# Expert weights scaled into diagonal matrices on VectorE instead of ScalarE, in two of three gather stages

## The edit

In "l0" and "l1" (not `halved`) ScalarE no longer does the two multiplications by the softmax weight and the two diagonals of a pair. VectorE does two instructions in their place, each of which scales the identity by the gelu and by the softmax weight at once. They stand in VectorE's order ahead of the dot of the next step, and the first waits for ScalarE's gelu of the pair. Stage "c" keeps its code.

```diff
@@ experts_act
-                if st in e.diag:
+                if e.halved and st in e.diag:
                     weigh_act(a, e, e.diag[st])
@@ before dot_dve
+        def diag_dve(v, e, g):
+            v.wait_ge(v.last, ("gelu2", e.key, g))
+            for x in (2 * g, 2 * g + 1):
+                v.wait_ge(("sum", e.key, e.ago[x]) if x in e.ago else None)
+                v.eng.tensor_scalar(e.dg(x), ident, DT[x // 128][:, x % 128:x % 128 + 1], gw_at(x // 16, x % 16, 1),
+                                    ALU.mult, ALU.mult).then_inc(*v.done("dg", e.key, x))
@@ experts_dve
                 if e.due is not None:
                     finish_dve(v, e, e.due)
                     e.due = None
+                if st in e.diag and not e.halved:
+                    diag_dve(v, e, e.diag[st])
                 for x in e.sum.get(st, ()):
                     if e.on_dve(x):
                         sum_dve(v, e, x)
```

## What the kernel has to compute

```python
def peer(h, w_q, subkeys, u, v):
        ...
        q = (xb @ w_q).reshape(PEER_BLOCK, PEER_HEADS, 2, PEER_DHALF)
        s = jnp.einsum('thpd,hpkd->thpk', q, subkeys).astype(jnp.float32)
        s1, i1 = lax.top_k(s[:, :, 0], PEER_TOPK)
        s2, i2 = lax.top_k(s[:, :, 1], PEER_TOPK)
        ...
        top, pos = lax.top_k(cand, PEER_TOPK)
        idx = jnp.take_along_axis(cidx, pos, axis=-1)
        g = jax.nn.softmax(top, axis=-1)
        ue, ve = u[idx], v[idx]
        act = jax.nn.gelu(jnp.einsum('td,thkd->thk', xb, ue).astype(jnp.float32), approximate=False)
        return jnp.einsum('thk,thkd->td', (g * act).astype(xb.dtype), ve)
```

## The kernel as it stood

| | |
|---|---|
| time, median of 3 runs (lowest to highest) | 3683.41 us (3679.93 to 3686.66) |
| the profiled execution: time, span | 3683.41 us, 3682.1 us |
| busy: TensorE, VectorE, ScalarE, GpSimd | 2995.2, 2312.6, 1139.3, 953.4 us |
| mean granted TensorE clock | 0.925 |
| chain that ended last: the gathers, TensorE L2133, VectorE L2173 | 25%, 7%, 7% of the span |
| VectorE's waits for gathered rows from 3120 to 3300 us | 7.1 us |
| the same in 3450 to 3650 us | 102.4 us |

### One profiled run, no edit

One profiled execution on the slowest core, in us unless ns is written; L12 is line 12 of the kernel. 1 busy time (PEld: TensorE's weight loads), 2 busy tenths in 40 slices (PEclk: granted clock), 3 DMA queues, 4 the chain that ended last, 5 costly groups with the idle time before them and its releaser, 6 DMA issues.

```text
span 3682.1 us, 29463 instructions
## 1 busy us (share of the span) xinstructions
PE 2995.2 (81%) x8793; PEld 1566.2 (43%) x8793; DVE 2312.6 (63%) x4860; ACT 1139.3 (31%) x2905; POOL 953.4 (26%) x842
## 2 busy tenths in 40 slices
PE   6898978689989688987888787777798888777776
PEld 1244437366533346834447332222244463233222
DVE  2346638699768757865764998544412459985444
ACT  1112122323322342312542444333312224443333
POOL 0000000222222113323322444434200015444332
PEclk7899978799999888998989999999989899999999
DMA  6666822599979658996865999999821159999997
GB/s 230 221 218 215 282 82 83 209 392 344 355 284 395 245 213 310 416 409 258 301 239 193 375 421 421 421 422 421 361 95 57 57 217 377 421 421 422 421 421 328
DMA packets 212976, 1102.26 MB, mean 299 GB/s; under 512 B 25076, under 2 KB 25408, under 8 KB 114512
## 3 DMA queue, kind: packets, MB, share of 16 engines
q0 software_dynamic: 114512, 818.87, 55.2%
q1 hardware_dynamic: 97168, 280.91, 21.2%
q10 hardware_dynamic: 1136, 0.61, 0.1%
HBM read 1099.18 MB, written 1.05 MB: 299 GB/s over the span
## 4 chain that ended last, share of the span: by engine, by line
PE 37%; DMA 28%; DVE 24%; ACT 5%; issue 4%; POOL 1%; SPq 0%; ACTq 0%; DVEq 0%; POOLq 0%
DMA AR<-in_uv,AR 25%; PE PS L776 10%; PE PS L2133 7%; DVE AR L2173 7%; PE PS L1077 3%; PE PS L2051 3%; PE PS L466 2%; DVE AR L349 2%; PE PS L1090 1%; PE PS L1565 1%; DMA AR<-in_w_in 1%; DVE AR L2168 1%; PE PS L595 1%; PE PS L758 1%; PE PS L386 1%
## 5 line engine op out<-in xcount | busy, mean ns | idle before, releaser
L2133 PE MATMUL PS<-AR 128*128 128x512 f32 x2456 | 1197.9, 633 | 375.8 <-ACT AR L2160 370.9
L2223 POOL DMA_INDIRECT AR<-in_uv,AR x768 | 878.1, 1143 | 1626.6 <-PE PS L2133 1049.3
L2173 DVE CUSTOM_DVE_ANT_0 AR<-AR 128x1024 f32<-128x1024 f32 x768 | 937.2, 1222 | 509.0 <-DMA AR<-in_uv,AR 506.8
L2133 PEld LDWEIGHTS PS<-AR 128*128 128x128 f32 x2456 | 468.0, 199 | 1057.5 <-ACT AR L2160 567.6
L776 PE MATMUL PS<-AR 128*128 128x512 f32 (+4 forms) x1176 | 503.5, 580 | 26.8 <-DMA AR<-in_w_in 11.6
L2145 ACT ACTIVATE AR<-AR 128x2 f32<-128x2 f32 x384 | 78.1, 203 | 1153.7 <-DVE AR L2173 1152.8
L776 PEld LDWEIGHTS PS<-AR 128*128 128x128 f32 x1176 | 221.0, 201 | 286.4 <-issue 247.2
L1077 PE MATMUL PS<-AR 128*128 128x256 f32 x1408 | 316.0, 383 | 2.0 <-DMA AR<-in_w_up_act 1.6
L1077 PEld LDWEIGHTS PS<-AR 128*128 128x128 f32 x1408 | 268.7, 192 | 61.4 <-issue 18.4
L349 DVE SCALAR_TENSOR_TENSOR AR<-AR,CC 128x512 f32<-128x512 f32 x280 | 212.9, 760 | 71.0 <-DMA AR<-in_w_mod 36.0
L2160 ACT ACTIVATE AR<-C,AR 128x128 f32<-128x128 f32 x614 | 246.5, 401 | 20.3
(11 more groups left out here) (225 smaller groups left out, 2490.0 us busy)
## 6 DMA issues: line engine op xcount, KB each, us to landing
AR<-in_w_ada SPq DMA_DIRECT2D x160, 256.0 KB, 6.2
AR<-in_w_in SPq DMA_DIRECT2D x56, 512.0 KB, 5.3
AR<-in_w_mod SPq DMA_DIRECT2D x48, 512.0 KB, 4.9
AR<-in_w_mod SPq DMA_DIRECT2D x96, 256.0 KB, 4.5
AR<-in_peer_w_q SPq DMA_DIRECT2D x48, 512.0 KB, 3.3
AR<-in_w_up_act SPq DMA_DIRECT2D x44, 512.0 KB, 9.0
AR<-in_w_up_lin SPq DMA_DIRECT2D x44, 512.0 KB, 8.6
AR<-in_w_down SPq DMA_DIRECT2D x44, 512.0 KB, 9.3
```

What stands on the lines that cost most here:

```text
L2133: ins = pe.eng.matmul(acc[i][hh], e.dg(x), e.buf(x)[:, 1024 + 512 * hh:1536 + 512 * hh], start=(x == e.on[False][i][0]), stop=(x == e.on[F ...
L2173: v.eng.tensor_tensor_reduce(e.buf(x)[:, 0:1024], e.buf(x)[:, 0:1024], norm2(e).H[e.tiles[x // 128]], 1.0, 0.0, ALU.mult, ALU.add, DT[x // ...
L2223: g.eng.indirect_dma_start(e.buf(x), None, D["uv"][e.l], bass.IndirectOffsetOnAxis(ap=idx_at(x // 16, x % 16, 1), axis=0)).then_inc(*land. ...
```

## On the chip

The kernel now needs 0.99% more time.

The changed kernel takes 3716.33 us (3713.74 to 3718.95, 4 runs) against 3683.05 us: ratio 1.0099, 95% interval 1.0085 to 1.0114, slower by 33 us. The profiled execution has a span of 3713.3 us.

A forecast was written before the change was run, and what follows sets the result against it. The gather queue (2.49 us a row) was to bound the latent stages, except the first 108 rows, where VectorE needs 2.70. Two stages at 11 us each make 22 us, less 1 us at the tails: 3703 us, range 3685 to 3715.

The forecast's parts named there:

- where it acts: Two latent expert stages: gather queue bounds from about row 109; in the first 108 rows VectorE is about 90% busy.
- the four ScalarE operations of a pair: Latent stages, between gelu and TensorE: they lie behind eleven row buffers and end nothing, except at each stage's tail.
- each tail: End of each latent stage: taking away the ScalarE operations gains about 0.5 us, 1 us for both stages.
- VectorE's time a row: First 108 rows of a latent stage: about 2.70 us a row against the queue's 2.49, 292 us for 108 rows.
- The scalings: VectorE, each pair: two 128x128 scalings of 287 ns each, some 0.27 to 0.3 us a row.
- The waits behind table reloads: VectorE waiting for the gelu where ScalarE reloads its table: about 0.6 us for each of 12 heads, 0.06 us a row.
- The base: VectorE's need before the change, first 108 rows: about 2.37 us a row, only 0.12 under the queue's 2.49.
- how much the buffers give back: Selection's end: gathers about 8 rows ahead, row 116 lands 11 us later than before; nothing won back in the rest.
- The other side: Selection part: scalings overlap neighbours, cost only 0.2 us a row, VectorE stays near 2.58 us, buffers absorb the lag; 3682 us.

## Review

### Why the direction was right and the size too small

**Main cause.** In each of the two latent stages VectorE does the dots and, for the first 108 rows, three selection instructions a row. With the scalings added it needs 2.71 us a row, which is more than the 2.49 us in which the gather queue delivers one, so the queue runs half empty (a gather lands 8.9 us after its issue instead of 18.6, at 384 to 391 GB/s instead of 421). In the two stages of the trace that costs 40.0 us; the median time of the whole kernel rose by 33 us. Three runs show it. With the scalings on VectorE for the other 148 rows of each stage alone, the stages took 631.1 and 630.1 us, as before (629.6 and 630.2). With two selection instructions a row instead of three and all scalings on VectorE, they took 631.4 us each. And the old kernel with as many idle extra scalings of the same size in the first 108 rows took 643.9 us a stage, 28.0 us more in the two. That is VectorE's time alone. Of the other 12 us some 9 went, and with them the waits for ScalarE's gelu, when the scalings were placed one step later. The last 3 no run separates.

**Right: where it acts.** The prediction said that from row 109 on the queue bounds the stage, so that more work on VectorE costs nothing there. VectorE's busy time rose from 48.9 to 61.8 us in the 100 us from 3400 us on, and the gathers kept their pace, 422 GB/s after 421.

**Right: the four ScalarE operations of a pair give nothing when taken away.** ScalarE's busy time fell by 356 us (1139.3 to 783.1), and no stage got shorter, not even where only the 148 rows behind the selection were moved (631.1 and 630.1 us). The time from the last dot to the end of the span went from 17.3 to 16.9 us, 0.4 us where about 0.5 was forecast for each tail.

**Right in the sum, off in its terms: VectorE's time a row.** Forecast 2.70 us, measured 2.707; 292 us for 108 rows, measured 292.4. The scalings were put at 0.27 to 0.30 us and take 0.30. The waits behind table reloads were put at 12 a stage of 0.6 us; there are five of 0.9 us in 96 rows, 0.05 us a row instead of 0.06. The base was put at 2.37 us a row, from all 108 rows less 7 us of waits for data; the rows after the 54th, which do wait, raise it. In the first 54 rows, which do not wait, a row took 2.34 us before and 2.71 after. So the change adds some 0.37 us and not 0.33, VectorE had 0.15 us a row to spare and not 0.12, and the two small errors cancelled by luck. The Trainium skill, "VectorE: DVE Perf Modes", section "Mode 2×_2P — use both read ports for one tensor", says that a float32 `tensor_scalar` can run at twice the rate of a `tensor_tensor`. By that page the scaling is a cheap form; this case's rows agree: from 128 to 512 columns a `tensor_scalar` grows from 287 to 492 ns, 0.53 ns a column, a `tensor_tensor` from 256 to 512 columns from 425 to 692 ns, 1.04 ns a column. It is cheap and still too dear here, at 0.30 us a row against the 0.15 to spare.

**Wrong: how much the buffers give back.** The prediction took it that, when the selection ends, the gathers stand about 8 rows ahead of VectorE and row 116 lands at once, so that 29 us of lag shrink to 11. Eight are issued ahead, but a gather takes 8.9 us to land, 3.3 rows of 2.7 us, and only four of the eight have landed. Row 116 lands 7.9 us after the dot of row 108 starts and not 2.5, which is 17.5 us later than before and not 11. VectorE, freed from the selection, goes from row 108 to row 120 in 19.7 us, 1.65 us a row, and from row 122 on it waits for data again: 12 rows, each (2.49 - 1.65) us faster than the queue, win back 10 us. So the two stages lose 20.7 and 19.3 us and not 11 each, together 40 us and not 22.

**Luck in the total.** The time of 3716.33 us lies just beyond the range of 3685 to 3715 us. 40 us of stages on top of the kernel before would have been near 3723. The part ahead of the stages came out 8.4 us shorter in the profiled execution, in code that is the same. The forecast of 3703 us was itself 21 us on top of the profiled span of 3682.1 us; on top of the time of 3683.41 us it would have been 3704.

**The other side.** The opposite case, in which the scalings cost 0.2 us a row and the buffers take up the lag, fails at its first term: the scalings take 0.30 us a row. Its idea holds where the pace is low enough: with two selection instructions a row the change cost 5.3 us.

**Ruled out.** One rival is that waiting for the gelu is the main cost. With the scalings placed one step later the waits went from 6.0 to 1.8 us in 260 us, a row took 2.645 us, and the two stages still lost 31 of the 40 us. Another is that scalings on VectorE disturb the gathers or hold the row buffers longer, whatever else VectorE does. With 148 of 256 rows scaled there, or all of them beside two selection instructions a row, the two stages together lost 1.3 and 3.0 us.

**Open.** The code ahead of the first latent stage is the same in all kernels, yet its end lies anywhere from 2023.6 to 2040.5 us in the traces. The run with scalings on VectorE only after row 107 has stages as before and is still 10.6 us slower (ratio 1.0018 to 1.0040); the excess in its trace lies outside the stages, and its cause was not found. With the changed kernel run again on another chip, the first latent stage began at 2032.2 us, as before (2032.1), the two stages took 38.1 us more and the median was 35.6 us above. All 17 runs on record of the changed kernel have a median of 3719.8 us (3713.7 to 3734.6). So the 33 us may lie at the low end of what the change costs.

### What to carry to other kernels

Ask for each stretch by how much the engine that receives the work is faster than what bounds the stretch, not how busy it is over the span: 63% over the span and 49% in the second half of the stage hid a stretch with 0.15 us of slack in 2.49. Buffers that are ahead by issue are not ahead by data: take the time that a transfer needs to land off the lead before counting on it to absorb a lag. If work must move to a nearly full engine, thin out what shares the stretch with it; the selection at two instructions a row instead of three took the cost from 33 to 5 us.

### What the runs showed of the hardware

- Two neighbouring 128x128 float32 scalings with two scalar operands each take 0.60 us together on VectorE, and a pair that waits for no other engine adds 0.64 us to its time: with extra scalings in the old kernel the first 54 rows took 2.66 us each, against 2.34.
- A ScalarE result of 0.20 us costs VectorE 0.39 us of idle time from the end of its own dot to the scaling that waits for it, where nothing lies between, as in the rows behind the selection (at 3355.17 us, for one).
- A table load of 1.28 us ahead of the gelu stands behind the wait for the dot (ScalarE sat idle for 3.90 us before it), so it adds itself to that hand-over: 0.87 us of idle time on VectorE in the example above, even with three short instructions between. The Trainium skill, "ScalarE: Activation LUTs", section "What ACT_TABLE_LOAD costs", gives about 1283 ns for the load, and the trace agrees; it adds about 1380 ns of drain to each switch, which this trace does not show here, as the gelu starts at 3192.66 us, right behind the load's end at 3192.64.
